# Folding three of four output chunks of a feed-forward down product, and finishing the context half of the last norm one piece earlier

**Trace summary.** The page is one execution under the profiler, slowest core; times in us unless marked ns, Lnnn a source line. Parts: engine busy times, 40 slices in busy tenths (PEclk is TensorE's granted clock), DMA queues, the critical chain, the costliest instruction groups (busy, mean ns, idle before and its releaser), DMA issues. The chain is left out here.

```text
span 3166.2 us, 33940 instructions
## 1 busy us (share of the span) xinstructions
PE 3006.0 (95%) x12718; PEld 2115.9 (67%) x12718; DVE 1620.0 (51%) x3605; ACT 815.2 (26%) x1892; POOL 351.5 (11%) x391
## 2 busy tenths in 40 slices
PE   8999999999999999998999999999999999988776
PEld 3666556758888888586776678888888744443222
DVE  3233454367773676413234447624226587777774
ACT  2222244321002100012122440010023354544443
POOL 0000000010000000100000000000000254433442
PEclk9999999999999999999999999999999999999999
DMA  6212111144442454643322224479533799999997
GB/s 242 87 60 66 54 54 53 54 148 137 125 136 67 147 156 132 205 138 107 107 76 65 73 93 157 148 256 319 197 117 96 268 415 420 420 421 420 420 417 316
DMA packets 280913, 584.86 MB, mean 185 GB/s; under 512 B 11752, under 2 KB 231784, under 8 KB 244400
## 3 DMA queue, kind: packets, MB, share of 16 engines
q0 software_dynamic: 51504, 338.98, 27.2%
q1 hardware_dynamic: 229248, 243.73, 23.9%
HBM read 581.58 MB, written 1.08 MB: 184 GB/s over the span
## 5 line engine op out<-in xcount | busy, mean ns | idle before, releaser
L815 PE MATMUL banks<-normed,weight_ring 128*128 128x512 f32 (+1 forms) x1280 | 484.4, 533 | 12.8 <-PEq L322 12.4
L815 PEld LDWEIGHTS banks<-normed,weight_ring 128*128 128x128 f32 x1280 | 242.7, 191 | 232.7 <-issue 221.8
L824 PE MATMUL banks<-weight_ring,normed 128*128 128x256 f32 x1408 | 318.8, 381 | 0.0
L3710 PE MATMUL banks<-weight_ring,work 128*128 128x512 f32 x512 | 251.7, 616 | 55.1 <-ACT work L3572 54.0
L824 PEld LDWEIGHTS banks<-weight_ring,normed 128*128 128x128 f32 x1408 | 263.8, 190 | 53.5 <-issue 19.4
L3710 PE MATMUL banks<-work 128*128 128x512 f32 x512 | 251.1, 613 | 41.0 <-ACT work L3572 38.8
L436 DVE CUSTOM_DVE_ANT_0 work<-work 128x1024 f32<-128x1024 f32 x176 | 209.2, 1223 | 114.4 <-DMA work<-ada_turned 52.6
L2164 PE MATMUL banks<-normed,weight_ring 128*128 128x256 f32 x1088 | 239.0, 383 | 6.6 <-ACT normed L2364 3.8
L2164 PEld LDWEIGHTS banks<-normed,weight_ring 128*128 128x128 f32 x1088 | 208.9, 192 | 36.2 <-ACT normed L2364 4.2
L1660 PE MATMUL banks<-branches,weight_ring 128*128 128x256 f32 (+1 forms) x656 | 209.2, 481 | 3.4 <-PEq L322 3.4
L3710 PEld LDWEIGHTS banks<-weight_ring,work 128*128 128x128 f32 x512 | 88.6, 191 | 166.3 <-ACT work L3572 102.5
(11 more groups left out here) (558 smaller groups left out, 3952.6 us busy)
## 6 DMA issues: line engine op xcount, KB each, us to landing
weight_ring<-w_in SPq DMA_DIRECT2D x98, 1024.0 KB, 5.3
weight_ring<-w_ffn_in SPq DMA_DIRECT2D x44, 1024.0 KB, 5.4
work<-ada_turned POOLq DMA_DIRECT2D x80, 512.0 KB, 3.8
work<-ada_turned POOLq DMA_DIRECT2D x16, 1536.0 KB, 9.1
weight_ring<-w_ffn_out SPq DMA_DIRECT2D x20, 1024.0 KB, 5.3
weight_ring<-w_out SPq DMA_DIRECT2D x12, 1024.0 KB, 5.4
weight_ring<-w_br_ml SPq DMA_DIRECT2D x8, 1024.0 KB, 5.2
weight_ring<-w_br_da SPq DMA_DIRECT2D x8, 1024.0 KB, 5.4
```

Of the source, the lines that this page charges most:

```text
L815: last = pe.matmul(proj_bank(tile)[:, since:T], w[:, kk, half * P:(half + 1) * P], c.h[:, kk, since:T], start=kk == 0, stop=kk == KT - 1)
L824: last = pe.matmul(proj_bank(tile)[:, x * CHUNK:(x + 1) * CHUNK], c.h[:, kk, j * P:(j + 1) * P], w[:, kk, :], start=kk == 0, stop=kk == KT ...
L3710: last = pe.matmul(c.banks[2 * t + half][:], diag[:, r, :], vrows[r][:, half * 512:(half + 1) * 512], start=e == t * H * K, stop=e == (t + ...
```

**Starting point.**

| what | us |
|---|---|
| median of three runs | 3171.95 |
| the profiled execution's own time | 3168.27 |
| its span, first to last instruction | 3166.2 |
| up product, 19 folded products | 1051.6 to 1281.45 |
| down product, six steps | 1281.45 to 1435.55 |
| last norm's latents and barrier, until TensorE works in the next stage | 1435.55 to 1445.78 |

**Computes.**

```
h  = modulate(rmsnorm(x, norm_g[0, 1]), shift, scale)
a, b = split(h @ w_ffn_in[0])            # 1024 -> 2 x 2816
x  = x + gate * ((silu(a) * b) @ w_ffn_out[0])   # 2816 -> 1024, the down product
h  = modulate(rmsnorm(x, norm_g[1, 0]), ...)     # the last norm of this stage, for layer 1
```

**Patch.** The first three chunks of the down product are folded, each over all 512 tokens in one step; the fourth is still split into context and latents. So there are five steps, and the context is complete one step from the end. For each folded chunk VectorE mixes the three cuts of the weight (`mix_cut`), unfolds the result into `spare` and adds that to the stream (`add_folded`). The tokens' mixtures (`down_sums`) are made once for all three chunks: for the first six pairs of tiles right behind their `feed`, for the last five when the up product is done. The 21 tiles of the modulation are dealt out between the mixtures: 5, 5, 6, 5. The waits of the added pieces: `mix_cut` waits for the cut's weights and until TensorE has used the mixture two before it; TensorE waits in each cut for `weights_mixed`. The sums of the three folded chunks come after the fourth chunk's context, and those of a later step after the first cut of the step that follows it.

```diff
-    BEFORE_OUT, BEFORE_DOWN, DOWN_FIRST = 32, 59, 12
-    down_steps = [(0, 0, 2), (1, 0, 2), (2, 0, 1), (3, 0, 1), (2, 1, 2), (3, 1, 2)]
+    BEFORE_OUT, BEFORE_DOWN, DOWN_FIRST = 32, 59, 10
+    FOLDED_DOWN, EARLY_PAIRS, LATE_PAIRS = 3, 6, 4
+    down_steps = [(0, 0, 2), (1, 0, 2), (2, 0, 2), (3, 0, 1), (3, 1, 2)]
...
+            def folded_down(d):
+                n = len(folded) + d
...
+                for cut, (k0, nk) in enumerate(cuts):
...
+                    pe.wait_ge(c.fed, pairs[-1] + 1)
+                    done(one(first, 0, their(0, 0), tokens(0, 0), True, True))
...
+                    one(second, 0, their(1, 0), tokens(1, 0), True, False)
+                    pe.wait_ge(c.weights_mixed, mixed_number(d, cut) + 1)
+                    pe.wait_ge(c.tokens_mixed, 4 + pairs[-1] + 1)
+                    done(one(second, 1, mixture(1), token_mixture(1), False, True))
...
+            for d in range(FOLDED_DOWN):
+                folded_down(d)
             for s, (chunk, p0, p1) in enumerate(down_steps):
+                if s < FOLDED_DOWN:
+                    continue
...
-                if s:
-                    sums(down_steps, s - 1, wide * KT, B_SUMS_2)
+                    if cut == 0 and s > FOLDED_DOWN:
+                        sums(down_steps, s - 1, wide * KT, B_SUMS_2)
+                if s == FOLDED_DOWN:
+                    for its in range(FOLDED_DOWN):
+                        sums(down_steps, its, wide * KT, B_SUMS_2)
...
+            def mix_cut(d, cut):
+                m, number, nk = mixed_number(d, cut), W_DOWN + d * len(cuts) + cut, cuts[cut][1]
+                out = weight_sums[:, m % 2, :, 0:nk // 2]
+                wait_weights(dve, number)
...
+                if m - 2 < len(folded):
+                    dve.wait_ge(c.folded_product, 4 * (m - 1))
+                else:
+                    wait_cut(dve, *divmod(m - 2 - len(folded), len(cuts)))
                 chain.mark(dve.tensor_tensor(out[:, 0], part_of(w, 0, 1), part_of(w, 1, 1), ALU.add))
...
                 if n + 1 < len(folded):
                     mix_weights(n + 1)
+                else:
+                    mix_cut(0, 0)
                 condition(2 if i == 0 else 1)
                 unfold(n)
                 if i:
                     feed(n, chunk)
+                if i and chunk < EARLY_PAIRS:
+                    mix_tokens(ffn[:, 2 * chunk:2 * chunk + 2, :], down_sums(chunk))
+            late = EARLY_PAIRS + LATE_PAIRS
+            mix_tokens(ffn[:, 2 * EARLY_PAIRS:2 * late, :],
...
+            mix_tokens(ffn[:, 2 * late:NF, :], down_sums(late))
+            mix_cut(0, 1)
...
-            for s in range(len(down_steps)):
-                if s < 2:
-                    condition(DOWN_FIRST if s == 0 else 9)
-                add(down_steps, s, P_DOWN, D_DOWN, B_DOWN, 5 * KT)
+            condition(5)
+            mix_cut(0, 2)
+            condition(DOWN_FIRST - 5)
+            mix_cut(1, 0)
+            unfold(len(folded))
+            add_folded(0)
+            mix_cut(1, 1)
+            condition(6)
+            mix_cut(1, 2)
+            condition(5)
+            mix_cut(2, 0)
+            unfold(len(folded) + 1)
+            add_folded(1)
+            mix_cut(2, 1)
+            mix_cut(2, 2)
+            unfold(len(folded) + 2)
+            add_folded(2)
+            for s in range(FOLDED_DOWN, len(down_steps)):
+                add(down_steps, s, P_DOWN - 2 * FOLDED_DOWN, D_DOWN, B_DOWN, 5 * KT)
...
             for s in range(len(down_steps)):
+                if s < FOLDED_DOWN:
+                    copy_first(len(folded) + s)
                 squares(down_steps, s, D_DOWN)
```

More of the change, by code:

```diff
@@ L1570, in tail_of_all, with down_sums, mixed_number, wait_cut @@
     B_OUT, B_SUMS, B_UP, B_DOWN = 0, KT, KT + 2, 4
-    B_SUMS_2 = B_DOWN + KT
+    B_SUMS_2 = B_DOWN + 4
+    def down_sums(pair):
+        if pair < 4:
+            its = c.mg[:, 2 * pair:2 * pair + 2, :].rearrange("p k t -> p (k t)")
+        elif pair == 4:
+            its = gates[1]
+        elif pair == 5:
+            its = c.big[:, NF:NF + 2, :].rearrange("p k t -> p (k t)")
+        elif pair < EARLY_PAIRS + LATE_PAIRS:
+            at = SUMS_AT + (pair - EARLY_PAIRS) * 4 * NCTX
+            its = c.work[:, at:at + 4 * NCTX]
+        else:
+            its = c.h[:, 4:6, :].rearrange("p k t -> p (k t)")
+        return its.rearrange("p (s k t) -> p s k t", s=4, k=1)
+    def mixed_number(d, cut):
+        return len(folded) + d * len(cuts) + cut
+    def wait_cut(engine, d, cut):
+        if cut == len(cuts) - 1:
+            engine.wait_ge(c.folded_product, 4 * (len(folded) + d + 1))
+        else:
+            engine.wait_ge(c.slot_used, d * (len(cuts) - 1) + cut + 1)
     def weight_of(n):
@@ L1598, in target_of @@
     def target_of(n):
+        if n >= len(folded):
+            return spare
         kind, i, chunk = folded[n]
@@ L1635, in wait_used @@
                     s, _, cut = down[n - W_DOWN]
-                    if cut == len(cuts) - 1:
-                        sp.wait_ge(c.product, P_DOWN + 2 * (s + 1))
+                    if s < FOLDED_DOWN:
+                        wait_cut(sp, s, cut)
+                    elif cut == len(cuts) - 1:
+                        sp.wait_ge(c.product, P_DOWN + 2 * (s - FOLDED_DOWN + 1))
                     else:
@@ L1713, in folded_product, with one, their, mixture @@
                 one(fourth, 1, their(1, 1), token_mixture(3)).then_inc(c.folded_product, 1)
+            def folded_down(d):
+                n = len(folded) + d
+                first, second, third, fourth = (c.banks[4 * (n % 2) + i] for i in range(4))
+                pe.wait_ge(c.folded_copied, n - 1)
+                for cut, (k0, nk) in enumerate(cuts):
+                    w, pairs = weights(W_DOWN + d * len(cuts) + cut)[:, 0:nk], range(k0 // 2, (k0 + nk) // 2)
+                    mixed = weight_sums[:, mixed_number(d, cut) % 2]
+                    opens, closes = cut == 0, cut == len(cuts) - 1
+                    def one(out, half, left, right, first_of_bank, last_of_bank):
+                        for k, pair in enumerate(pairs):
+                            last = pe.matmul(out[:, half * NCTX:(half + 1) * NCTX], left(k), right(pair),
+                                             start=opens and first_of_bank and k == 0,
+                                             stop=closes and last_of_bank and k == len(pairs) - 1)
+                        return last
+                    def their(inputs, outputs):
+                        return lambda k: part_of(w, inputs, outputs)[:, k]
+                    def mixture(i):
+                        return lambda k: mixed[:, i, k]
+                    def tokens(inputs, half):
+                        return lambda pair: quarter(ffn, 2 * pair + inputs, half)
+                    def token_mixture(i):
+                        return lambda pair: down_sums(pair)[:, i, 0]
+                    def done(last):
+                        if closes:
+                            last.then_inc(c.folded_product, 1)
+                    pe.wait_ge(c.fed, pairs[-1] + 1)
+                    done(one(first, 0, their(0, 0), tokens(0, 0), True, True))
+                    if opens:
+                        pe.wait_ge(c.folded_read, 4 * (n - 2) + 1)
+                    one(second, 0, their(1, 0), tokens(1, 0), True, False)
+                    pe.wait_ge(c.weights_mixed, mixed_number(d, cut) + 1)
+                    pe.wait_ge(c.tokens_mixed, 4 + pairs[-1] + 1)
+                    done(one(second, 1, mixture(1), token_mixture(1), False, True))
+                    if opens:
+                        pe.wait_ge(c.folded_read, 4 * (n - 2) + 3)
+                    one(third, 0, mixture(0), token_mixture(0), True, False)
+                    done(one(third, 1, mixture(2), token_mixture(2), False, True))
+                    if opens:
+                        pe.wait_ge(c.folded_read, 4 * (n - 2) + 4)
+                    one(fourth, 0, mixture(3), tokens(1, 1), True, False)
+                    last = one(fourth, 1, their(1, 1), token_mixture(3), False, True)
+                    done(last)
+                    if not closes:
+                        last.then_inc(c.slot_used, 1)
@@ L1776, in _ @@
                         if cut == 0 and p0 == 0:
-                            pe.wait_ge(c.folded_read, 4 * (len(folded) - (2 if t < 4 else 1) + 1))
+                            pe.wait_ge(c.folded_read, 4 * (len(folded) + 2))
                         elif cut == 0:
@@ L1780, in _ @@
                         for k in range(k0, k0 + nk):
-                            if s == 0 and half == 0 and k % 2 == 0:
-                                pe.wait_ge(c.fed, k // 2 + 1)
                             last = product(B_DOWN + t, w, half, ffn, p0, p1, (k,), k0, NF)
@@ L1803, in condition, with mix_tokens @@
                     next(conditioning)
-            def mix_tokens(source, out):
```

(13 more changed lines are left out.)

10 lines of the change are left out of this document (added).

**Predicted.** TensorE was taken to bound the up and down products, with its operands now behind VectorE's wait for modulation loads. - 13.8 + 16.0 + 1.8 = + 4.0 us gave 3176.0 us on the median, range 3165 to 3187.

**After the run.** The edit hardly moved the run time (+0.30%).

The changed kernel takes 3181.57 us (median of six runs, 3178.61 to 3185.4) against 3171.6 of the kernel before in the same series: a ratio of 1.0030, with a 95% interval of 1.0019 to 1.0042. It is slower by 10 us. The range of the prediction holds the time; the likeliest case, no change within 0.2%, did not come, but the slower one with a chance of 0.31. That the time lies in the range is owed to its width, which takes in most of the slower case.

The account below looks back on a forecast made before the run.

Parts of the forecast that it names:

- the likeliest case: Down product: VectorE behind the modulation's loads at the pace of before; + 4 us, within 0.2%; chance 0.47.
- the slower one: Rival, down product: modulation loads land late more often, behind weight loads; + 6.5 us at 5.0 each, up to + 16.9; chance 0.31.
- what TensorE saves: Down product: three folded chunks take 99.8 us and replace 113.6 us of full and split products; 13.8 us saved.
- The sum: Whole kernel: - 13.8 saved, + 16.0 stalls, + 1.8 clock, together + 4.0 us.
- The waits: Down product: TensorE stalls for VectorE's late mixtures in chunks 1 and 2, 5.5, 2.6 and 7.8 us, together 16.0.
- the pace of the tiles: VectorE, down product: modulation tiles keep the earlier kernel's pace, five in 12.0 us and ten in 27.4.
- The clock: TensorE, down product: lower clock after a stall; only the last stall's loss counts, 0 to 1.8 us, taken as 1.8.
- Loads at their shortest: Rival, down product: modulation loads take 3.8 us each, - 4.3 us; from 3.6 on it counts as faster; chance 0.17.
- The rule of the Trainium skill: Modulation loads: 2.0 us plus bytes over 436 GB/s, an estimated 3.2 us for 512 KB; not followed in the forecast.
- The context's half of the norm: End of the down product: 7.2 us of norm work fits beside two cuts of 12.1 us, at no cost.
- The four fetches at the end: End of the down product: all four next-stage loads start there, 5.3 us per 1 MB, and cost nothing.
- The early mixtures in the up product's loop: VectorE, up product: four operations per pair of tiles, 1.7 us, fit its free third and cost nothing.

Follow-up runs that it names:

- experiment 3: Changed kernel with the 21 modulation tiles dealt out anew (2, 3, 2, 3, 3, 2, 3, 3 between mixtures, three behind the last), all work kept: 3159.97 us, ratio 0.9959.
- experiment 1: Changed kernel with the last 21 modulation tiles neither loaded nor waited for, VectorE's operations kept: 3160.63 us, ratio to the kernel before 0.9964.
- experiment 2: Kernel before the change with the same 21 modulation loads left out: 3171.08 us, ratio 0.9994.
- experiment 6: Changed kernel with GpSimd adding the first chunk's pairs of squares after its last load instead of before its last nine: 3182.57 us, a single run.
- experiment 4: Changed kernel with 16, 8 and 17 useless matmuls keeping TensorE busy during three waits for mixtures: 3180.53 us, ratio 1.0020.
- experiment 5: Changed kernel with its last 21 modulation tiles loaded by half, 256 KB instead of 512, VectorE's operations kept: 3176.02 us, ratio 1.0002.
- experiment 7: The changed kernel with its 21 modulation tiles dealt out anew between the mixtures, measured once more, unchanged: 3165.16 us, ratio 0.9970.
- experiment 8: The changed kernel with its last 21 modulation tiles loaded by half, measured once more in a single run: 3176.2 us.

**Why the prediction was right and wrong.**

**Right: what TensorE saves.** The sum had 13.8 us. With no waits (experiment 3) the chunks take 99.7 us, against 99.8 as worked out; to the next stage 13.4 are saved, as the wait ahead of the last sums is 1.0 us instead of 0.6.

**Right: where it is given back.** The waits were foreseen as 0, 5.5, 2.6 and 7.8, for the third cut of chunk 0, the first and third of chunk 1 and the first of chunk 2. They are 1.78, 6.86, 0.94 and 7.73, 17.3 in all instead of 16.0. That the last one agrees to 0.1 us is chance: the mixture came 5.1 us later than foreseen, and TensorE, held up and slowed before, asked for it as much later. Experiments 1 to 3 show the cause as given: the loads, through the place of the tiles in the list.

**Wrong: the size, by 6.5 us** (+ 4.0 foreseen, + 10.5 in the profiled executions, + 10.0 in the medians). The step that failed is the pace of the tiles, "Now the pace of before". The average load was as before, 4.8 us where waited for, against 4.7. But which loads meet a weight load had changed. Before, SyncE issued a weight load when the loads of the third to the sixth tile had gone, which took 3.8, 4.6, 3.8 and 3.7 us from issue to use; the seventh tile's load, 1.0 us behind it, took 6.15:

```profile
1295.38 0.37 SPq L1648 DMA_DIRECT2D weight_ring<-w_ffn_out  x1
```

The changed kernel starts the tiles 9.8 us later, and SyncE issues a weight load just then, at the end of the first cut. The loads of the third to the fifth tile, the first behind it, took 4.4, 5.0 and 5.0 us (SyncE, then GpSimd):

```profile
1296.16 0.37 SPq L1678 DMA_DIRECT2D weight_ring<-w_ffn_out  x1
```

```profile
1297.88 0.53 POOL L406 DMA_DIRECT2D work<-ada_turned  x1 [18.79 <-DVEq L442]
1299.37 0.53 POOL L406 DMA_DIRECT2D work<-ada_turned  x1 [0.96 <-DVEq L442]
1303.85 0.53 POOL L406 DMA_DIRECT2D work<-ada_turned  x1 [3.95 <-DVEq L442]
```

That the weight load makes the difference is read from these times; no run moves a weight load by itself. The first five tiles took 13.8 us instead of 12.0, the next five, with the mixture between, 16.5 instead of 15.4, and the tenth ended at t = 42.7 instead of 39.5. The mixtures and the unfolding behind it took 11.7 instead of 10.0, and 0.9 of that are operations slowed beside GpSimd's additions (experiment 6), which the prediction didn't have. So the first cut of chunk 2 was mixed at t = 91.1 instead of 86.0: 5.1 us of the 6.5. The clock is another 0.8: the lower level behind the last wait cost 2.6 us, not 1.8. Taking that loss only once was right (experiment 4). The longer wait ahead of the last sums is 0.4.

**The rivals.** The slower case had been drawn as loads that land late more often, with 5.0 us as the point from which it decides. The average stayed below that, and yet the time went the way of this rival, by the position of few loads rather than by their average. Loads at their shortest didn't come: in the changed kernel those waited for took 3.6 to 6.5. (The shortest in the kernel before was 3.74, a little less than the 3.8 of the sum.) The rule of the Trainium skill quoted above (DMA: Bandwidth & Descriptors, section Anatomy of one DMA — SWDGE path), a constant and the bytes over a rate, fits the difference of the shortest ones: 3.6 us for 512 KB here and 2.9 for 256 KB in experiment 5 differ by 0.7. By the rule that is an estimated 0.6. Both times, counted from issue to use, are 0.3 to 0.4 us longer than the rule has them. What the sum missed is not in it: the three loads issued within 0.2 us behind a weight load took 5.8 to 6.5.

**Right: what costs nothing.** The context's half of the norm ended 5.4 us ahead of the last product. The four fetches at the end delayed nothing, as TensorE's idle time at the border shows. The early mixtures in the up product's loop cost TensorE no wait. The later end of the context's half was not undone by itself; the profile alone tells that it is covered.

**What to carry to other kernels.**

An engine that is busy for 40% of the time may still have no time to give: what counts is how long its list takes, waits for loads included. When its results become operands of the bounding engine, each item of the list needs a due time, and work that waits for a load goes where nothing behind it is due; the same work in another order was worth 17 to 23 us here (experiments 7 and 3, each kernel against the kernel before in its own series). A pace measured in one position does not carry over to another where other loads come in between.

**What was not expected of the hardware.**

- After waits of 6.9 and 7.7 us TensorE went on at the lower clock for some 6.2 and 5.2 us, longer than the 3.5 us behind the 7.9 us of the earlier trace rows. That one row was no firm price: at the same border, behind the same 7.9 us, the first 16 records took 8.5 to 9.8 us in the traces of this case, 7.1 at full clock, so that the loss was 1.4 to 2.7 us (the sum took 1.8).
- A later stage that the change doesn't touch runs partly at the lower clock in some runs and not in others, which moved it by some 7 us (from 133.7 us in the kernel before to 140.7 in experiment 3, between the rows of its start and end) and spread the runs of one kernel over 10 us and more. Between these rows the profiled executions of the kernel before, the changed kernel and experiments 2 and 6 took 133.5 to 134.2 us, those of experiments 1, 3, 4, 5, 7 and 8 138.1 to 140.9. What sets how often it comes stays open.
- VectorE's mixing of 512 elements with both inputs in SBUF took 1.21 and 1.10 us beside GpSimd's additions, 0.69 without; GpSimd's two additions took 1.9 us beside it, 1.4 alone. The Trainium skill (SBUF — State Buffer, section Who interferes with whom) has a VectorE operation with two SBUF inputs and a GpSimd operation that reads SBUF exclude each other. The rows agree with that.

```profile
1335.08 1.91 POOL L2181 TENSOR_TENSOR normed<-normed 128x256 f32<-128x256 f32 x2 [7.64 <-ACT normed L2117]
```
